# First stripes after a norm in k-order by row groups, with VectorE centring five rows of eight

### What is the reference?

```python
def layer_norm(x, g, b):
    xf = x.astype(jnp.float32)
    mu = jnp.mean(xf, axis=-1, keepdims=True)
    var = jnp.mean(jnp.square(xf - mu), axis=-1, keepdims=True)
    return ((xf - mu) * lax.rsqrt(var + LN_EPS) * g + b).astype(x.dtype)
...
def conv_ffn(x, hist, w_up, conv_w, conv_b, w_down):
    a, gate = jnp.split(x @ w_up, 2, axis=-1)
    a_conv, hist = causal_dwconv(a, hist, conv_w, conv_b)
    return (jax.nn.gelu(a_conv) * gate) @ w_down, hist
```

### What was edited?

- The first two stripes are computed together: for the first token half rows 0 to 4 of stripe 0, then of stripe 1, then the second half's averages, then rows 5 to 7 of both; stripes 2 and 3 follow. For the second half stripes 0 and 1 go row by row together.
- GpSimd centres rows 0 to 2 of each half, VectorE rows 3 to 7.
- The splits of the first four pieces stand at other places between the rows.
- In `up0` and `up1` the splits of pieces 4 and 5 stand right behind the eviction of stripe 0 on ScalarE, and around the first convolution on VectorE.
- The operations on the rows to come (`shifted`) are grouped otherwise.
- The load of the compression weights `w1` (2 MB) starts once eight pieces of `in1` are done, instead of at the norm's end.

```diff
--- before.py
+++ after.py
@@ -84,6 +84,11 @@
 
     n = max(1, m) if m < FULL[r] else FULL[r] - 1 + h * (KC - 1 - FULL[r]) + m - FULL[r] + 1
     return norms_before(r, 9, 7) + n
+
+
+def centred_at(r, h, m):
+
+    return (6 * r + 3 * h + m if m < 3 else 10 * r + 5 * h + m - 3) + 1
 
 
 def rows_at(r, h, m):
@@ -303,8 +308,8 @@
         ln_hi = sem("ln_hi")
         w1_in = sem("w1_in")
         hist_in = sem("hist_in")
-        ln_sum, ln_mean, ln_sq, ln_var, ln_std, ln_rs, ln_nrm, ln_x = (
-            sem(n) for n in ("ln_sum", "ln_mean", "ln_sq", "ln_var", "ln_std", "ln_rs", "ln_nrm", "ln_x"))
+        ln_sum, ln_mean, ln_cen, ln_sq, ln_var, ln_std, ln_rs, ln_nrm, ln_x = (
+            sem(n) for n in ("ln_sum", "ln_mean", "ln_cen", "ln_sq", "ln_var", "ln_std", "ln_rs", "ln_nrm", "ln_x"))
         ln_first, ln_shift_sum, ln_shift, ln_z01, ln_w = (
             sem(n) for n in ("ln_first", "ln_shift_sum", "ln_shift", "ln_z01", "ln_w"))
         ln_sqs, ln_delta, ln_dd, ln_v, ln_cen_pool = (
@@ -1252,6 +1257,7 @@
 
         def NSA_POOL(po, stores, hist_store):
             po.wait_ge(ln_x, 32)
+            po.wait_ge(pieces, PB["in1"] + 8)
             po.dma_start(w1, A["w1"]).then_inc(w1_in, 16)
             po.wait_ge(freed[0], SB["out1"])
             po.wait_ge(freed[1], SB["out1"])
@@ -1403,18 +1409,37 @@
 
             def halves_first(name, r, rhs):
 
+                def part(s, h, k):
+                    for w_part, v_part in ((0, 0), (0, 1), (1, 0)):
+                        mm = pe.matmul(ps[:, 2 * s + h, 0:HT], split[s][w_part][:, k * 128:(k + 1) * 128], rhs(k)[v_part][:, TOK[h]],
+                                       start=k == 0 and w_part + v_part == 0, stop=k == KC - 1 and w_part == 1)
+                    return mm
+
                 for h in range(2):
-                    pe.wait_ge(half_added, halves_added(r, h, FULL[r] if h == 0 else KC - 1))
-                    for s in range(4):
+                    if h:
+                        pe.wait_ge(half_added, halves_added(r, 1, KC - 1))
+                    else:
+                        pe.wait_ge(half_added, halves_added(r, 1, 5) if FULL[r] == 4 else halves_added(r, 0, KC - 1))
+                        for s in range(2):
+                            pe.wait_ge(freed[s], SB[name])
+                    if h == 0:
+                        for s in range(2):
+                            pe.wait_ge(w_lo, PB[name] + (s + 1))
+                            for k in range(5):
+                                pe.wait_ge(ln_x, rows_at(r, 0, k))
+                                part(s, 0, k)
+                        norm_sums(r, 1)
+                    for k in range(0 if h else 5, KC):
+                        pe.wait_ge(ln_x, rows_at(r, h, k))
+                        for s in range(2):
+                            mm = part(s, h, k)
+                            if h and k == KC - 1:
+                                mm.then_inc(pieces, 1)
+                    for s in range(2, 4):
                         if h == 0:
                             pe.wait_ge(w_lo, PB[name] + (s + 1))
-                            if s < 2:
-                                pe.wait_ge(freed[s], SB[name])
-                            if s == 1:
-                                pe.wait_ge(half_added, halves_added(r, 1, 5) if FULL[r] == 4 else halves_added(r, 0, 7))
-                        ready = (lambda k: pe.wait_ge(ln_x, rows_at(r, h, k))) if s == 0 else None
-                        between = (lambda: norm_sums(r, 1)) if h == 0 and s == 0 else None
-                        mm = half_stripe(2 * s + h, s, KC, rhs, h, True, True, ready, between)
+                        for k in range(KC):
+                            mm = part(s, h, k)
                         if h:
                             mm.then_inc(pieces, 1)
 
@@ -1835,23 +1860,21 @@
                 moments(0)
                 deviation(0)
                 square(full, 1)
-                out_high(0, 0)
+                out_high(0, 0, 1)
                 if full == 4:
                     square(5, 1)
-                out_high(0, 1)
                 next_high(0)
                 out_high(0, 2, 3)
+                next_high(1)
                 if full == 4:
                     square(6, 1)
-                out_high(0, 4, 5)
+                out_high(0, 4)
                 square(7, 1)
-                next_high(1)
-                out_high(0, 6)
+                out_high(0, 5, 6, 7)
                 next_high(2)
-                out_high(0, 7)
+                next_high(3)
                 moments(1)
                 deviation(1)
-                next_high(3)
                 out_high(1, *range(KC))
 
             def ffn(layer):
@@ -1862,7 +1885,7 @@
                     j = jb * 2 + u
                     b = 4 * u if peeled else 0
 
-                    if not (peeled and u == 0):
+                    if not peeled:
                         hi(PB[name] + jb * 4 + (2 * u + 2), (2 * u + 2) % 4, PB[name] // 4 + jb + (1 + (u + 1) // 2))
                     act.wait_ge(pieces, PB[name] + jb * 4 + (2 * u + 1))
                     if not peeled:
@@ -1882,12 +1905,14 @@
                     act.activation(ffn_g[:, u, SEQ:T].rearrange("p (b w) -> p b w", b=NB),
                                    conv_sample(ffn_c[:, u, :]),
                                    ACT.Gelu_apprx_tanh).then_inc(fa.sem, 1)
-                    if not (peeled and u == 0):
+                    if not peeled:
                         hi(PB[name] + jb * 4 + (2 * u + 3), (2 * u + 3) % 4, PB[name] // 4 + jb + (1 + (u + 1) // 2))
                     act.wait_ge(freed[1], SB[name] + j + 1)
                     act.activation(bigs[:, bass.ds(j, 1), :], big[:, 22 + u:23 + u, :], ACT.Copy).then_inc(hid_hi, 1)
 
                 row(0, 0, True)
+                hi(PB[name] + 4, 0, PB[name] // 4 + 2)
+                hi(PB[name] + 5, 1, PB[name] // 4 + 2)
                 gelu(0, 0, True)
                 row(0, 1, True)
                 gelu(0, 1, True)
@@ -2135,9 +2160,14 @@
 
                 def scaled(h, m):
 
-                    ve.wait_ge(ln_cen_pool, rows_at(r, h, m))
+                    ve.wait_ge(ln_cen_pool if m < 3 else ln_cen, centred_at(r, h, m))
                     ve.scalar_tensor_tensor(out=y[:, m, TOK[h]], in0=y[:, m, TOK[h]], scalar=K["ln_g"][:, 8 * r + m:8 * r + m + 1],
                                             in1=ln_row(r, 1)[:, TOK[h]], op0=ALU.mult, op1=ALU.mult).then_inc(ln_nrm, 1)
+
+                def center(h, m):
+
+                    ve.wait_ge(ln_delta, 2 * r + h + 1)
+                    ve.tensor_tensor(y[:, m, TOK[h]], y[:, m, TOK[h]], ln_row(r, 0)[:, TOK[h]], ALU.subtract).then_inc(ln_cen, 1)
 
                 def out_low(h, m):
 
@@ -2168,17 +2198,14 @@
                         ve.wait_ge(ln_first, 2 * r + 2)
                         for k in range(2):
                             ve.tensor_tensor(y[:, k, :], y[:, k, :], shift, ALU.subtract).then_inc(ln_z01, 1)
-                        shifted(2)
-                        shifted(3)
-                    if m >= 2:
-                        shifted(m + 2)
+                    if 1 <= m < 4:
+                        for k in ((2, 3, 4), (5, 6), (7,))[m - 1]:
+                            shifted(k)
                 if full == 4:
                     lo(*next_piece(name, 4))
                     add(4, 0)
-                    shifted(6)
                     lo(*next_piece(name, 5))
                     add(5, 0)
-                    shifted(7)
                     add(6, 0)
                     add(7, 0)
                 else:
@@ -2192,38 +2219,44 @@
                 add(full, 1)
                 inverse(0)
                 scaled(0, 0)
+                center(0, 3)
+                scaled(0, 1)
+                out_low(0, 0)
                 if full == 4:
                     add(5, 1)
-                scaled(0, 1)
-                out_low(0, 0)
+                center(0, 4)
                 scaled(0, 2)
                 out_low(0, 1)
+                center(0, 5)
                 next_low(0)
                 scaled(0, 3)
                 out_low(0, 2)
+                next_low(1)
                 if full == 4:
                     add(6, 1)
+                center(0, 6)
                 scaled(0, 4)
                 out_low(0, 3)
+                add(7, 1)
+                center(0, 7)
                 scaled(0, 5)
                 out_low(0, 4)
-                add(7, 1)
                 scaled(0, 6)
                 out_low(0, 5)
                 scaled(0, 7)
                 out_low(0, 6)
                 out_low(0, 7)
-                next_low(1)
+                next_low(2)
+                next_low(3)
                 variance(1)
-                next_low(2)
                 inverse(1)
-                for m in range(KC + 1):
+                scaled(1, 0)
+                for m in range(1, KC + 1):
+                    if m + 2 < KC:
```

(30 more changed lines are left out.)

### What did one profiled run look like?

How to read it: one execution, slowest core, us unless ns; L and a number is a source line. 1 busy time by engine, 2 the same in 40 slices (tenths; PEclk the granted TensorE clock), 3 DMA queues, 4 the chain that set the end, 5 groups by cost and what they waited for, 6 DMA issues and landing times.

```text
span 1884.2 us, 35011 instructions
## 1 busy us (share of the span) xinstructions
PE 1772.8 (94%) x13058; PEld 1591.7 (84%) x13058; DVE 1023.2 (54%) x1536; ACT 694.6 (37%) x1271; POOL 401.2 (21%) x644
## 2 busy tenths in 40 slices
PE   8999989999999998997888898898979899999997
PEld 8999888999999998996555666575659899999997
DVE  3356577545554445225888663645646745545445
ACT  3222224333332223214777644443442433333223
POOL 0006235000000222010000344444526200000114
PEclk9999799999999999996999999998989999999999
DMA  6221022222222323250000287857742222222322
GB/s 258 89 68 57 34 108 71 99 81 88 89 89 86 92 74 124 89 185 12 1 1 1 71 295 229 295 187 264 250 150 79 72 89 89 89 88 83 91 84 77
DMA packets 90926, 206.19 MB, mean 109 GB/s; under 512 B 13353, under 2 KB 52810, under 8 KB 90066
## 3 DMA queue, kind: packets, MB, share of 16 engines
q1 hardware_dynamic: 73026, 145.00, 23.5%
q0 software_dynamic: 16800, 54.76, 8.5%
q10 hardware_dynamic: 1008, 5.16, 0.7%
HBM read 188.10 MB, written 16.76 MB: 109 GB/s over the span
## 4 chain that ended last, share of the span: by engine, by line
PE 80%; DVE 11%; ACT 3%; issue 3%; DMA 2%; SPq 1%; DVEq 0%; ACTq 0%; POOL 0%; POOLq 0%
PE ps L1384 53%; PE ps L1399 5%; PE ps L748 3%; PE ps L749 3%; PE ps L860 2%; PE ps L678 2%; PE ps L692 2%; PE ps L751 2%; PE ps L752 1%; DVE rest L1095 1%; DVE piece_parts L1914 1%; DVE slots L2139 1%; DMA slots<-in_slc_v 1%; SPq L532 1%; DVE x_parts L2147 1%
## 5 line engine op out<-in xcount | busy, mean ns | idle before, releaser
L1384 PE MATMUL ps<-x_parts,piece_parts 128*128 128x272 f32 x5952 | 754.7, 290 | 8.4 <-DVE x_parts L1928 8.2
L1384 PEld LDWEIGHTS ps<-x_parts,piece_parts 128*128 128x128 f32 x5952 | 750.9, 190 | 11.4 <-DVE piece_parts L1914 8.2
L1914 DVE TENSOR_TENSOR piece_parts<-ring,piece_parts 128x1024 fp32r<-128x1024 f32 (+1 forms) x200 | 256.1, 1286 | 246.5 <-ACT piece_parts L1682 242.3
L1682 ACT ACTIVATE piece_parts<-ring 128x1024 fp32r<-128x1024 f32 (+1 forms) x200 | 205.8, 1032 | 163.7 <-DMA ring<-in_w_down 98.9
L1384 PE MATMUL ps<-big_parts,piece_parts 128*128 128x272 f32 x1568 | 250.8, 292 | 6.4 <-DVE big_parts L1248 6.4
L1384 PEld LDWEIGHTS ps<-big_parts,piece_parts 128*128 128x128 f32 x1568 | 219.0, 192 | 8.5 <-issue 8.1
L962 ACT ACTIVATE chunk_hi<-slots 128x512 fp32r<-128x512 f32 x128 | 78.8, 627 | 155.1 <-PE ps L751 155.0
L1134 DVE TENSOR_TENSOR slots_low<-slots,chunk_hi 128x512 fp32r<-128x512 f32 x128 | 86.3, 690 | 67.4 <-ACT chunk_hi L962 67.1
L1384 PE MATMUL ps<-hidden_parts,piece_parts 128*128 128x272 f32 x592 | 122.2, 288 | 0.0
L748 PE MATMUL ps<-chunk_hi,x_parts 128*128 128x512 f32 x256 | 104.0, 406 | 3.0 <-ACT chunk_hi L962 2.8
L2389 POOL COPY slots<-slots 128x2 f32 (+1 forms) x44 | 9.3, 211 | 448.3 <-ACT slots L1873 448.3
(11 more groups left out here) (324 smaller groups left out, 2410.7 us busy)
## 6 DMA issues: line engine op xcount, KB each, us to landing
ring<-in_w_up SPq DMA_DIRECT2D x88, 512.0 KB, 3.4
ring<-in_w_in SPq DMA_DIRECT2D x48, 512.0 KB, 3.4
ring<-in_w_down SPq DMA_DIRECT2D x32, 512.0 KB, 3.5
slots<-in_cmp_k SPq DMA_DIRECT2D x128, 128.0 KB, 4.7
slots<-in_cmp_v POOLq DMA_DIRECT2D x128, 128.0 KB, 2.6
slots<-in_slc_k SPq DMA_DIRECT2D x128, 128.0 KB, 3.1
slots<-in_slc_v POOLq DMA_DIRECT2D x96, 128.0 KB, 4.5
ring<-in_w_out SPq DMA_DIRECT2D x16, 512.0 KB, 3.4
```

What stands on the lines that cost most here:

```text
L1384: mm = pe.matmul(ps[:, 2 * psum_set + h, 0:HT], split[slot][w_part][:, k * 128:(k + 1) * 128], rhs(k)[v_part][:, TOK[h]], start=start and ...
L1682: act.activation(split[s][0][:, 0:size], raw[s][:, 0:size], ACT.Copy).then_inc(w_hi, 1)
L1914: ve.tensor_tensor(split[s][1][:, 0:size], raw[s][:, 0:size], as_f32(split[s][0][:, 0:size]), ALU.subtract).then_inc(w_lo, 1)
```

### How fast was the old version?

| what | value |
|---|---|
| median of 3 runs | 1881.85 us (1880.01 to 1886.11) |
| the profiled execution | 1885.79 us, span 1884.2 us |
| TensorE busy (PE) | 1772.8 us, 94% of the span |
| VectorE busy (DVE) | 1023.2 us, 54% |
| ScalarE busy (ACT) | 694.6 us, 37% |
| GpSimd busy (POOL) | 401.2 us, 21% |
| chain that ended last | PE 80%, DVE 11%, ACT 3%, DMA 2% |
| TensorE busy from 285 to 334 us (norm 0 into `up0`) | 44.29 of 49 us, granted clock 0.97 |
| from 697 to 745 us (norm 1 into `in1`) | 43.10 of 48 us, clock 0.96 |
| from 1447 to 1496 us (norm 2 into `up1`) | 43.24 of 49 us, clock 0.97 |

### Did it help?

Slower: a run takes 0.56% more time than it did.

The changed kernel took 1896.62 us (median of 8 runs, 1888.65 to 1898.24) beside 1885.24 us of the kernel before in 8 runs (1880.01 to 1886.38). The ratio is 1.0056, with a 95% interval of 1.004 to 1.0072: slower by about 10.5 us. The profiled execution has a span of 1896.7 us against 1884.2; it was the longest of the eight.

A forecast was written before the change was run, and what follows sets the result against it. TensorE was taken to bound the kernel, starving in the first four stripes after each norm. Losses of 3, 2 and 3 us less a 2.4 us gain made about 6 us lost: 1887.5 us, range 1880 to 1896.

The forecast's parts named there:

- the second half's averages: First up-projection: the second half's mean and variance, behind 30 half matmuls and needing row 4, come at 308 us instead of 302.
- the first up-projection: After the first norm, TensorE resumes at 335 us instead of 332: 3 us lost.
- the second: The second up-projection, taken as similar to the first, loses 2 us.
- a lower clock: Longer idling of TensorE around the three norms keeps its clock low for 3 us more in all.
- the odd input projection: Without the compression weights' load beside piece 4, TensorE resumes near 739.5 us instead of 741.9: 2.4 us gained.
- the chain of the late piece: First up-projection: stripe 0 ends at about 324 us; piece 4's landing and two splits move the convolution from 325.2 to 330.
- the 2.62 us wait for the fourth stripe's split: First up-projection: TensorE's last wait, 2.62 us, goes, since both late splits come before the second half's rows.
- The last low part of the new activation: First up-projection: it comes at about 323 us instead of 321.5, VectorE making up most of its delay, not all.
- The centring: VectorE reaches row 4 later, behind five centrings and an earlier split; then, freed of GpSimd's contention, it makes up most.

### Why was the prediction right in direction and too small?

The prediction was 1887.5 us, 1880 to 1896, with slower as the likelier side: a loss of about 6 us. Measured was a loss of 0.56%, about 10.5 us; the median of 1896.62 us lies just above the range, and 1.0056 times the 1881.85 us it started from is 1892.4 us, within it. The forecast added 3 us for the first up-projection, 2 for the second and 3 for a lower clock, and took off 2.4 for the odd input projection. In the traces these four came to 6.4, 2.7, 4.5 and 2.9 us, a loss of 10.7 instead of 5.6.

**Main cause.** The kernel is slower because TensorE, out of accumulators, stands still between the fourth and the fifth stripe of both up-projections, 4.93 and 5.38 us, and then runs at a granted clock of 0.67 and 0.51 for six microseconds; with the delay before the wait the two up-projections lose 11.6 us. Two parts of the change make the wait together. The paired stripes end stripe 0 together with stripe 1, at 327 us (324 with the stripes one after the other again), and only then may weight piece 4 be loaded into its slot. The splits of pieces 4 and 5 stand before the first convolution, so VectorE does nothing until piece 4 has landed, and the eviction that frees the accumulators comes at the end of convolution, gate and high part. Against the kernel before, the ratio was 1.0056 (1.004 to 1.0072) with the whole change, 1.0017 (1.0005 to 1.003) with the splits alone put back, 1.003 (1.0018 to 1.0041) with single stripes alone, 1.0022 (1.0006 to 1.0038) with both, and 0.9985 (0.9969 to 1.0001) with the old order of the coming rows as well. The parts do not add up, since they make the same wait: in the first up-projection it fell from 4.93 us to 2.02 with the splits alone put back and to 3.08 with single stripes alone, and with both 2.75 us were left, then for piece 4's split.

**Right: the chain of the late piece.** The prediction said that stripe 0 ends with stripe 1, piece 4 is loaded only then, and its landing and two splits stand in front of the convolution. It put the convolution at about 330 us; it came at 333.09, three microseconds late like the end of stripe 0 (324 said, 327 measured). From its start to the free accumulators it allowed 5 us, and 5.3 were needed. Right too was that the 2.62 us wait for the fourth stripe's split goes: from 312.88 us TensorE ran 20.67 us without a stop.

**Too small: the second half's averages.** They were put at 308 us and came at 310.78. Of the 2.8 us, 1.9 were there before the norm's second half began, and the 18 matmuls ahead of the averages (on one token half) took 4.45 us, twice the 2.3 us of full clock: behind a wait of 3.71 us the granted clock was 0.50. The last low part of the new activation was put at 323 us and came at 324.97, nearly all of it the same 1.9 us. So the first up-projection resumed 6.4 us late instead of 3, and the second lost 2.7 us where 2 were put.

**Too small: the clock.** 3 us were allowed for all three norms. The two up-projections alone lost 1.76 and 2.75 us behind the resume, besides what was lost ahead of the averages. The Trainium skill, page "TensorE: Matmul & The Clock Gate", section "What's actually happening", gives the clock two states, 1.2 and 2.4 GHz; the 0.51 of the second resume agrees with a stretch almost wholly in the lower.

**Missed: the grouped rows.** The prediction has no term for the grouping of the operations on coming rows. It delayed norm 0's first averages by 1.9 us: with the old order alone put back the interval that leads to them went from 29.83 to 27.93 us, as in the kernel before.

**Right in size, in part by luck: the odd input projection.** 2.4 us were expected from the later load of the compression weights; 2.9 came, but the later load alone did not bring them. With that load alone moved in the kernel before, piece 4 was ready 3 us before TensorE needed it and TensorE resumed no sooner, 46.12 us after the first averages against 44.92; its ten runs were 0.2% faster all the same (0.998, 0.9965 to 0.9995), which the trace does not place. The row of the kernel before could have told: TensorE's own wait at the resume was 0.15 us, so an earlier piece 4 could give no more there. With the earlier splits, the centring on VectorE and the later load in place, and nothing else of the change, the interval was 42.13 us, and TensorE's 2.6 us wait for the fourth stripe's split was gone. That the earlier splits make the gain is the likeliest reading; no run has them without the centring or without the later load. The later load is probably needed too: with the early one piece 4's split ended at 741.8 us, 44.8 us after the first averages.

**The centring** on VectorE was taken as a burden ahead of the averages and as a relief after them. With it, its order of rows and splits and the later load alone, the second half's averages came 1.5 us later than before, counted from the first half's, and the time was level (a ratio of 0.9985). In the second half VectorE spent 8.7 us on all eight rows with five centrings among them (316.24 to 324.97 us). The kernel before took 10.2 us (311.23 to 321.47), but with a weight split of 1.2 us in between: without it 9.0. So the five centrings cost VectorE nothing there, and the gain beyond that is small.

### What carries over to other kernels?

Where loading a piece waits for the product of an older one, an order that finishes several stripes together also finishes the first of them later: count the load, the splits and whatever stands behind them in each engine's queue from that point. Do not put work that needs a late transfer ahead of work on the critical path in an in-order queue; with the splits put back behind the convolution two thirds of the loss here was gone. Before crediting a transfer with a gain, look at the bottleneck engine's own wait: 6.05 us of waiting on ScalarE were 0.15 us on TensorE.

### What did the runs show of the hardware?

A wait of TensorE can cost more than its length. The traces of the changed kernel and its variants have eleven waits of 2.02 to 5.38 us ahead of the fifth stripe of an up-projection. Behind ten of them the granted clock of the next 6 us was 0.51 to 0.74, and the rest of the up-projection took 1.0 to 2.8 us longer than in the kernel before, where that clock was 1.00. Length alone does not tell: the longest wait cost most (5.38 us, 2.8 us behind it), but one of 2.02 us still cost 1.5 us (276.26 instead of 274.79 us, splits put back), while behind one of 2.06 us (both parts put back, second up-projection) the clock was 1.00 and nothing was lost (274.78 instead of 274.69 us).

VectorE's row operation of 0.49 us takes 1.0 us while GpSimd adds rows: in the changed kernel a scaling started at 295.81 us took 1.02 us beside a GpSimd addition of 295.62 to 296.53 us, and that addition took 0.91 us where one at 292.21 us had taken 0.77. The Trainium skill, "Trainium Architecture — The Big Picture", section "What this means for kernel authors", says that of the engines only VectorE and GpSimd contend for a shared port pair and that it is a lock and not a split. The slowing of both agrees with the contention; that it is a lock no run here shows.

A small transfer issued right ahead of a 512 KB piece is slow to land. With both parts put back, GpSimd's load of the stored convolution rows was issued 0.2 us before the piece, and GpSimd waited 4.00 us for it. In the traces of all eight kernels, two such loads each, the wait was 3.1 to 4.0 us in the six cases where the piece followed within 0.4 us, and 2.1 to 2.5 us in the ten where it followed 1 us or more later. That the piece's traffic is the reason is the likeliest reading; no run moved the piece alone.
